# A pooling and causal convolution layer rewritten as one stage with narrow tap products

### Which function is being tuned?

```python
proj = h @ ab_w_in[i]
u_pool, u_val, u_gate = jnp.split(proj, ab_cuts, axis=-1)
y_pool = pool_mixer(u_pool, pool_w[i], pool_scale[i])
y_conv = conv_module(u_val, u_gate, conv_w[i], conv_b[i], conv_ln_g[i], conv_ln_b[i])
y = jnp.concatenate([y_pool, y_conv], axis=-1) @ ab_w_out[i]

# pool_mixer, per group g of 128 channels (windows 2, 4, 8, 16)
mean = (c0[:, 1:] - lo_sum) / count[None, :, :, None]     # causal trailing mean
y = jnp.einsum('bsgc,gcd->bsgd', mean - uf, pool_w) * pool_scale

# conv_module: depthwise, 31 taps
z = a * jax.nn.sigmoid(gate)
z = lax.conv_general_dilated(z, conv_w[:, None, :], window_strides=(1,),
                             padding=[(CONV_KERNEL - 1, 0)], feature_group_count=CONV_WIDTH_3, ...) + conv_b
zf = (zf - mu) * lax.rsqrt(var + NORM_EPS) * ln_g + ln_b  # mean and variance over the 512 channels
return jax.nn.silu(zf)
```

### What was edited?

The two first stages and the output products become one stage, joined to the one ahead of it. The input products come in the order gate, value, pooled part. The conv weights are loaded by one transfer during the input products, copied four times by GpSimd and turned onto partitions by 16 small products; from them GpSimd makes, in one instruction, 128 tap matrices of 128 x 32. The gated values are copied into four shifted versions of 32 channels each, by 32 transfers within SBUF: 16 issued by SyncE and 16 by GpSimd, half of them for the first two channel groups. A tap product then takes four taps of 32 channels at once (128 partitions in, 32 output rows), and 128 of them make the whole convolution on TensorE, in four column groups. The pooled products stand between the two halves of the convolution, and the output products of the pooled half between the steps of the norm. The constant "stack" is widened from 16 to 32 columns; the router of the norm tail takes the first 16 of them.

```diff
@@ const_layout, const_table, LnTail (router)
-                    ("slot_no", CAP), ("pool_count", 4 * 16), ("stack", E),
+                    ("slot_no", CAP), ("pool_count", 4 * 16), ("stack", CAP),
...
-    put("stack", p[:, None] % CAP == np.arange(E)[None, :])
+    put("stack", p[:, None] % CAP == np.arange(CAP)[None, :])
...
 def pool_conv(m, in_stream, out_stream, a, tail):
...
+    C, B, S, J = 4, 4, 4, 8
...
+    PAD = CONV_K - 1
+    OFF = 16
+    SHIFTED = T + S * (J - 1)
     ar, w = m.arena, m.work
...
+    gate, value = (ar[:, x:x + 1024].rearrange("p (c t) -> p c t", c=C) for x in (0, 1024))
+    zp = ar[:, 2048:2048 + C * (T + 32)].rearrange("p (c t) -> p c t", c=C)
+    z4 = ar[:, 3200:3200 + C * B * SHIFTED].rearrange("p (c b t) -> p c b t", c=C, b=B)
+    taps = ar[:, 7744:11840].rearrange("p (c b j n) -> p c b j n", c=C, b=B, j=J)
...
+    cw_rows = ar[0:CONV_K, 3200:5248].rearrange("p (i s n) -> p i s n", i=C * B, s=S)
...
+    halves = [[m.arena_r[:, x:x + 1024].rearrange("p (c t) -> p c t", c=C) for x in xs] for xs in ((0, 2048), (1024, 3200))]
+    (pool_high, pool_low), (conv_high, conv_low) = halves
     late = m.late
...
+    lv = [w[:, x:x + (C - max(k - 1, 0)) * (T + OFF)].rearrange("p (c t) -> p c t", t=T + OFF)
+          for k, x in enumerate((0, 2304, 1088, 3392, 4352))]
...
+    rows_of_taps = m.ps[:, 7, :].rearrange("p (i k) -> p i k", i=C * B)
+    def conv(c):
+        return m.ps[:, 4 + c // 2, c % 2 * T:c % 2 * T + T]
+    def second(c):
+        return m.ps[:, 6 + c // 2, c % 2 * T:c % 2 * T + T]
+    proj = Projection(m, in_stream, ("scaled", "scaled", "scaled"), {GATE: gate, VALUE: value, POOLED: lv[0][:, :, OFF:]}, late.rows_of)
+    def lhs(i, t):
+        high, low = halves[i // C]
+        return [x[:, i % C, t * P:(t + 1) * P] for x in (high, low)]
+    out = Out(m, out_stream, DC, lhs, tail)
...
+        own = {n: s["out_" + n] for n in tail.names}
+        def shifted(engine, half, blocks, landed):
+            groups = slice(2 * half, 2 * half + 2)
+            for b in blocks:
+                for k in range(S):
+                    engine.dma_start(z4[32 * k:32 * k + 32, groups, b, :], zp[32 * b:32 * b + 32, groups, k:k + SHIFTED]).then_inc(landed, 16)
         @block.sync
         def _(sp):
+            sp.wait_ge(m.used, in_stream.begin)
+            sp.dma_start(cw_loaded, a["conv_w_3"][0].rearrange("k (i n) -> k i n", n=32)).then_inc(s["conv_w_loaded"], 16)
+            sp.dma_start(pw, a["pool_w_3"][0].rearrange("g c d -> c g d")).then_inc(s["pool_w_loaded"], 16)
+            in_stream.fill(sp, 4)
+            sp.wait_ge(s["cw_spread"], 1)
+            for half in range(2):
+                sp.wait_ge(s["gated"], half + 1)
+                shifted(sp, half, (0, 1), s["first_shifted"] if half == 0 else s["last_shifted"])
             in_stream.fill(sp, in_stream.n)
+            tail.sync(sp, own)
+            out_stream.fill(sp, out_stream.n)
+        @block.gpsimd
+        def _(pool):
+            pool.wait_ge(s["conv_w_loaded"], 16)
+            pool.tensor_copy(cw_rows, bview(cw_loaded, 2, S)).then_inc(s["cw_copied"], 1)
+            pool.memset(zp[:, :, 0:PAD], 0.0).then_inc(s["zeroed"], 1)
+            pool.memset(zp[:, :, PAD + T:], 0.0).then_inc(s["zeroed"], 1)
+            for k in range(5):
+                pool.memset(lv[k][:, :, 0:OFF], 0.0).then_inc(s["zeroed"], 1)
+            pool.wait_ge(s["cw_moved"], S)
+            pool.tensor_tensor(taps.rearrange("p c b j n -> p (c b j) n"), bview(m.const("stack"), 1, C * B * J),
+                               bview(cw.rearrange("p i j -> p (i j)"), 2, 32), ALU.mult).then_inc(s["taps_made"], 1)
+            for half in range(2):
+                pool.wait_ge(s["gated"], half + 1)
+                shifted(pool, half, (2, 3), s["first_shifted_too"] if half == 0 else s["last_shifted_too"])
         @block.tensor
         def _(pe):
+            def spread_taps():
+                pe.wait_ge(s["cw_copied"], 1)
+                for i in range(C * B):
+                    last = pe.matmul(rows_of_taps[:, i, :], cw_rows[:, i].rearrange("p s n -> p (s n)"), ident[0:CONV_K, 0:32], start=True, stop=True)
+                last.then_inc(s["cw_spread"], 1)
+            def convolve(half):
+                pe.wait_ge(s["first_shifted"] if half == 0 else s["last_shifted"], 16 * 2 * S)
+                pe.wait_ge(s["first_shifted_too"] if half == 0 else s["last_shifted_too"], 16 * 2 * S)
+                for c in (2 * half, 2 * half + 1):
+                    for j in range(J):
+                        for b in range(B):
+                            last = pe.matmul(conv(c)[32 * b:32 * b + 32, :], taps[:, c, b, j, :], z4[:, c, b, S * j:S * j + T],
+                                             start=(j == 0 and c % 2 == 0), stop=(j == J - 1), tile_position=(0, 32 * b), skip_group_check=True)
+                last.then_inc(s["conv_done"], 1)
+            def chunk(i):
+                if i < C:
+                    pe.wait_ge(s["pool_low"], i + 1)
+                else:
+                    pe.wait_ge(s["conv_low"], i - C + 1)
+                out.chunk(pe, i)
             for u in range(3):
                 for k in range(4):
                     proj.quarter(pe, s, u, k)
...
+                    if (u, k) == (0, 3):
+                        late.spread(pe, s["spread"])
+                    if (u, k) == (0, 3):
+                        spread_taps()
+            pe.wait_ge(s["taps_made"], 1)
+            convolve(0)
+            pe.wait_ge(s["means_ready"], 1)
+            pe.wait_ge(s["pool_w_loaded"], 16)
+            for g in range(C):
+                last = pe.matmul(second(g), pw[:, g, :], dm[:, g, :], start=True, stop=True)
+            last.then_inc(s["pooled"], 1)
+            convolve(1)
+            chunk(0)
+            pe.wait_ge(s["biased"], C)
+            for t in range(TT):
+                for c in range(C):
+                    last = pe.transpose(m.ps[:, 4 + t, c * P:(c + 1) * P], acc[:, c, t * P:(t + 1) * P], ident)
+            last.then_inc(s["acc_turned"], 1)
+            chunk(1)
+            chunk(2)
+            pe.wait_ge(s["normed"], 1)
+            pe.wait_ge(s["pool_low"], C)
+            for c in range(C):
+                for t in range(TT):
+                    last = pe.transpose(second(c)[:, t * P:(t + 1) * P], tn[:, t, c * P:(c + 1) * P], ident)
+            last.then_inc(s["back_turned"], 1)
+            chunk(3)
+            chunk(4)
+            chunk(5)
+            pe.wait_ge(s["conv_low"], C - 1)
+            out.finish(pe, own["answered"], lambda: pe.wait_ge(s["conv_low"], C))
+            tail.tensor(pe, own)
         @block.scalar
         def _(act):
             for u in range(3):
                 for k in range(4):
                     proj.highs(act, u, k)
+                    if (u, k) == (1, 1):
+                        act.wait_ge(s["vector_freed"], proj.vector_count[GATE])
+                        act.activation(gate, gate, ACT.Sigmoid).then_inc(s["sig_out"], 1)
+                    if (u, k) == (1, 0):
+                        act.wait_ge(s["cw_spread"], 1)
+                        for i in range(S):
+                            rows = slice(32 * i, 32 * i + 32)
+                            act.copy(cw[rows], rows_of_taps[rows].rearrange("p i (j s) -> p i j s", s=S)[:, :, :, i]).then_inc(s["cw_moved"], 1)
+            act.wait_ge(s["pooled"], 1)
+            for c in range(C):
+                act.activation(pool_high[:, c, :], second(c), ACT.Copy, scale=scale[:, c:c + 1]).then_inc(s["pool_high"], 1)
+            act.activation(rstd, m.const("ones")[:, 0:TT], ACT.Sqrt).then_inc(s["silu_warm"], 1)
+            out.highs(act, 6)
+            act.wait_ge(s["eps_added"], 1)
+            act.activation(rstd, rstd, ACT.Sqrt).then_inc(s["std_ready"], 1)
+            act.activation(m.small[:, 98:99], m.const("ones")[:, 0:1], ACT.Silu).then_inc(s["silu_warm"], 1)
+            out.highs(act, DC)
+            act.wait_ge(s["back_turned"], 1)
+            for c in range(C):
+                act.activation(yT[:, c, :], second(c), ACT.Silu, bias=lb[:, c:c + 1], scale=lg[:, c:c + 1]).then_inc(s["conv_out"], 1)
+                act.wait_ge(s["conv_out"], c + 1)
+                act.copy(conv_high[:, c, :], yT[:, c, :]).then_inc(s["conv_high"], 1)
+            out.scalar(act, own)
         @block.vector
         def _(dve):
+            link = chain(dve, s["steps"])
+            def gated(half):
+                groups = slice(2 * half, 2 * half + 2)
+                dve.tensor_tensor(zp[:, groups, PAD:PAD + T], value[:, groups, :], gate[:, groups, :], ALU.mult).then_inc(s["gated"], 1)
             for u in range(3):
                 for k in range(4):
                     proj.lows(dve, u, k)
@@ -3441,136 +3600,55 @@
                         if u == 1:
                             late.moved(dve, s["spread"], s["spread_moved"])
                         proj.leave_vector(dve, s, u - 1, None)
...
```

(119 more changed lines are left out.)

### Where does the old version spend its time?

How to read it: one execution, slowest core, us unless ns; L and a number is a source line. 1 busy time by engine, 2 the same in 40 slices (tenths; PEclk the granted TensorE clock), 3 DMA queues, 4 the chain that set the end, 5 groups by cost and what they waited for, 6 DMA issues and landing times. The chain is left out here.

```text
span 2841.8 us, 34779 instructions
## 1 busy us (share of the span) xinstructions
PE 2529.0 (89%) x14801; PEld 1814.9 (64%) x14801; DVE 1217.6 (43%) x1881; ACT 934.1 (33%) x1490; POOL 59.1 (2%) x60
## 2 busy tenths in 40 slices
PE   9898787877998889879978989999789999998998
PEld 7642222236732233228767877998789899887997
DVE  6620000026612000016666564655655565566654
ACT  5420000016510000014454434544554454434543
POOL 0010000001010000001000000000000000001000
PEclk9999999998999999999999999999989999989999
DMA  7099999993299999999223435555245555544452
GB/s 270 24 429 427 424 427 428 428 391 130 90 421 425 426 426 426 428 357 259 76 76 125 155 127 170 164 185 186 79 134 179 192 178 182 167 150 147 149 184 76
DMA packets 229162, 690.43 MB, mean 243 GB/s; under 512 B 35953, under 2 KB 135233, under 8 KB 205328
## 3 DMA queue, kind: packets, MB, share of 16 engines
q1 hardware_dynamic: 227728, 685.06, 64.3%
q0 software_dynamic: 1280, 3.15, 0.4%
HBM read 687.09 MB, written 5.28 MB: 244 GB/s over the span
## 5 line engine op out<-in xcount | busy, mean ns | idle before, releaser
L520 PE MATMUL accumulators<-xT_halves,weight_highs 128*128 128x256 f32 (+1 forms) x4400 | 816.7, 288 | 14.5 <-DVE weight_lows L267 4.9
L267 DVE TENSOR_TENSOR weight_lows<-weight_ring,weight_highs 128x1024 fp32r<-128x1024 f32 (+1 forms) x504 | 610.8, 1229 | 434.1 <-ACT weight_highs L258 429.6
L520 PEld LDWEIGHTS accumulators<-xT_halves,weight_highs 128*128 128x128 f32 (+1 forms) x4400 | 696.5, 195 | 24.3 <-issue 14.0
L258 ACT CAST weight_highs<-weight_ring 128x1024 fp32r<-128x1024 f32 (+1 forms) x504 | 517.3, 1042 | 437.5 <-PE accumulators L520 426.4
L520 PE MATMUL accumulators<-xT_halves,weight_lows 128*128 128x256 f32 (+1 forms) x2200 | 629.5, 286 | 0.0
L1777 PE MATMUL accumulators<-weight_ring,arena 128*32 128x512 f32 x2048 | 467.7, 617 | 97.7 <-DMA weight_ring<-in_moe_w_up 50.9
L520 PEld LDWEIGHTS accumulators<-xT_halves,weight_lows 128*128 128x128 f32 (+1 forms) x2200 | 427.8, 194 | 0.5
L1777 PEld LDWEIGHTS accumulators<-weight_ring,arena 128*32 128x32 f32 x2048 | 134.5, 113 | 423.0 <-issue 422.7
L520 PE MATMUL accumulators<-weight_highs,arena_halves 128*128 128x512 f32 x1040 | 333.3, 398 | 12.5 <-PEq L361 5.4
L1777 PE MATMUL accumulators<-weight_ring,work 128*32 128x512 f32 x896 | 207.3, 617 | 34.6 <-DMA weight_ring<-in_moe_w_down 24.1
L520 PEld LDWEIGHTS accumulators<-weight_highs,arena_halves 128*128 128x128 f32 x1040 | 199.6, 192 | 57.6 <-issue 11.9
(11 more groups left out here) (438 smaller groups left out, 1988.2 us busy)
## 6 DMA issues: line engine op xcount, KB each, us to landing
weight_ring<-in_moe_w_gate SPq DMA_DIRECT2D x64, 2048.0 KB, 18.7
weight_ring<-in_moe_w_up SPq DMA_DIRECT2D x64, 2048.0 KB, 19.0
weight_ring<-in_moe_w_down SPq DMA_DIRECT2D x56, 2048.0 KB, 18.9
weight_ring<-in_ffn_w_gate SPq DMA_DIRECT2D x44, 1024.0 KB, 5.3
weight_ring<-in_ffn_w_up SPq DMA_DIRECT2D x44, 1024.0 KB, 5.3
weight_ring<-in_ffn_w_down SPq DMA_DIRECT2D x44, 1024.0 KB, 4.8
weight_ring<-in_l_w_in SPq DMA_DIRECT2D x38, 1024.0 KB, 5.1
weight_ring<-in_moe_w_down SPq DMA_DIRECT2D x32, 512.0 KB, 14.0
```

The lines of the kernel that those rows point to most:

```text
L258: act.copy(p.high(), p.raw()).then_inc(self.high_ready, 1)
L267: dve.tensor_tensor(p.low(), p.raw(), p.high().bitcast(F32), ALU.subtract).then_inc(self.low_ready, 1)
L520: last = pe.matmul(out, left[a], right[b], start=(start and i == 0), stop=(stop and i == 2), **kw)
```

### How long did it take before?

| | |
|---|---|
| time, median of 3 runs | 2847.45 us (2847.34 to 2849.79) |
| the profiled execution | 2843.57 us, span 2841.8 us |
| TensorE busy | 2529.0 us (89%) |
| VectorE busy | 1217.6 us (43%) |
| ScalarE busy | 934.1 us (33%) |
| GpSimd busy | 59.1 us (2%) |
| mean granted TensorE clock | 0.958 |

### What was expected?

TensorE's own work was taken as the bound: some 40 us from 2012.6 us plus 10 us of waits, so output products end near 2062 instead of 2094.0 us, 32 us less; predicted 2815 us, 2804 to 2831.

### Faster or slower?

The edit saved 1.2% of the run time.

The changed kernel takes 2812.2 us (median of 4 runs, 2809.42 to 2818.97) beside 2847.39 us before: ratio 0.9882, interval 0.9864 to 0.9899, or 35 us less. The profiled execution has a span of 2809.5 us (before 2841.8 us) at a mean clock of 0.961.

A forecast was written before the change was run, and what follows sets the result against it.

The forecast's parts named there:

- the stretch: Mixer, last input product to first output product: TensorE waits 56.7 us on the serial pool and convolution stage, all on the path.
- TensorE as the bound of what is left: Mixer behind the input products: from 2012.6 us TensorE has some 40 us of work of its own.
- The price of the narrow products: Mixer's convolution: 128 products of 256 columns at half the experts' 231 ns per 512 columns, 14.8 us.
- Ten microseconds of waits: Mixer behind the input products: an estimated 10 us for first shifted copies (3 to 4 us behind), second copies and norm.
- Weights "loaded and spread during the input products" at no cost: Mixer's input products: conv weights loaded and spread there, removing the wait for them; no time added for it.
- The way to a slower kernel: Mixer's convolution: copies serialize at 2.4 us each, narrow products neither overlap nor get full clock; about 2853 us, slower 0.03.

### Why was the prediction right, and where two of its steps failed?

Predicted were 2815 us (2804 to 2831); 2812.2 us were measured. The direction, the stretch and the size hold, but the size holds by luck: two pairs of errors cancel, one inside the price of the narrow products and one between the waits and the loading of the weights.

**The main cause.** The stretch between the last input and the last output product of the mixer fell from 81.3 to 41.3 us, because the whole convolution now takes 14.2 us of TensorE and leaves VectorE and ScalarE free, where before it took some 32 us (2023.7 to 2055.6 us): TensorE's half was done at 2052.5 us, VectorE's, 24.5 us of 31 taps for two channel groups, at 2055.6 us. It rests on products into 32 output rows running side by side in four column groups: with the same products issued one column group after the other, 45.5 us instead of 14.2, the kernel took 2845.5 us, as long as before (ratio 1.000, 0.9991 to 1.0010). The number of products gives nothing: the narrow form needs 128, and the diagonal matrices of before would need 124 for all four channel groups, at the same 216 ns from one record to the next; four narrow ones start in that time. Nothing else that was tried alone comes near it: loading the conv weights early in the old kernel gave 7 us, and putting the output products behind the norm cost the new one 7 us (2819.1 against 2812.2).

**TensorE as the bound of what is left: right.** The prediction put some 40 us of TensorE's work behind the input products; the chain after adds up to 40 us: 7.1 + 7.0 for the convolution, 1.9 for the pooled products, 0.9 + 0.9 for the two turns of the norm and 3.0 + 5.5 + 13.7 for the output products.

**The price of the narrow products: right by two slips.** The prediction took 231 ns for a product of 512 columns from the narrow products of the expert layers (207.3 us for 896) and halved it for 128 products of 256 columns, 14.8 us; 14.2 were measured. But such a float32 product is recorded twice, so the 896 records were 448 products, and the row read rightly gives 256 records at 115 ns, 29.6 us. And the experts go round two column groups at a time (their code steps through pairs, and their records start in pairs 430 ns apart), while the taps go round four. One slip halved the count, the other missed the second doubling of the rate. The runs show the doublings: at a clock of 1.00 one narrow record starts every 216 ns in one column group, two in two groups, four in four. The whole convolution took 45.5 us in one group, 23.0 in two and 14.2 in four; the first two are less than the steps add up to, because at each change of the column group some records of both groups run side by side. The Trainium skill, "TensorEngine Tiling (Array Packing)", Theoretical Speedup, gives up to 4 times for a dimension of 32 or less; the traces agree, with four records in the 216 ns of one.

**Ten microseconds of waits: wrong.** The prediction added 10 us of waits for the shifted copies and the norm. 1.6 us were left, ahead of the first tap product: they ended when the last copy that it needs, SyncE's eighth, had landed (at 2022.0 us, the product started at 2022.1 us). GpSimd's had landed at 2020.0 us, and the tap matrices had been made by 2003.7 us. The second copies had landed while the first half of the convolution ran, and the output products of the pooled half covered the norm: VectorE was through with it at 2046.2 us, TensorE with the output products in between at 2047.5 us. The margin is 1.2 us.

**Weights "loaded and spread during the input products" at no cost: wrong.** The prediction added nothing for it. This step failed by 7.9 us (from the norm's turn to the last input product 45.4 us, before 37.6), the other half of the cancellation. The 16 small products stand in TensorE's own line between two input products. With 15 of them left out the mixer was 6.9 us shorter, and the clock stayed at 1.00, where with all 16 it was at the lower level from about 1993 to 2000 us. The wait ahead of them, 0.9 us for GpSimd's copy, was in both kernels, and so is not what lowered the clock. Had the step been seen, and the waits with it, the sum would have been the same.

**The way to a slower kernel: did not come.** The prediction gave it to copies that serialize on their queue at 2.4 us each and products that neither overlap nor get the full clock. GpSimd issued its 16 copies at 547 ns each, 8.6 us in all, beside SyncE's 16, and the last landed 14 us after the gated values were begun (2012.5 to 2026.3 us), not 38 us; the products overlapped, at a clock of 1.00. Without the overlap the kernel was no faster than before (2845.5 us), so this part of the rival was the one to price.

**Left open.** In three of the kernels tried (one column group after the other; one group with two channel groups in turn; output products behind the norm) the first tap products waited 2.0 to 2.6 us, and the clock was at its lower level for part of the first half of the convolution. In the changed kernel, with 1.6 us, it stayed at 1.00. Nothing ahead of the wait differs between these kernels; why the copies landed later there, no run tells.

### What carries over to other kernels?

A tail on which several engines hand one result round is shortened most by giving its bulk to the engine that is waiting: price it there at the rate of the pattern that will run, with the records per product and the column groups in turn counted from the code. Put independent products of that engine into the steps that have to stay serial, here 8.4 us of output products over a norm. Small products are not free because they are short: place and count them as work of TensorE, and look at the clock behind them.

### What did the runs show of the hardware?

- Narrow float32 products (128 rows in, 32 rows out, 256 columns, two records each), at a granted clock of 1.00: every 216 ns one record started in one column group, two in two groups in turn, four in four. A full-width record of 256 columns had the same step of 216 ns. The loads of the narrow weights took 110 ns each.
- In one column group the step was 216 ns whether neighbours added to one place or to two in turn. Each change from one column group to the next gave back about 0.8 us, so the averages were 171 ns a record with 7 changes in 128 records and 197 ns with 3.
- 32 records of 32 columns each took 4.7 us; the granted clock fell to the lower level some 2.6 us after their start and stayed there for about 7 us, though TensorE shows as busy throughout. A wait of 0.9 us before a single such product was followed by no fall.
- 16 copies within SBUF issued by GpSimd took 547 ns each to issue and 2.6 us (median) to land; SyncE's took 3.0 us (median) to land. They overlapped.
